# Order of the query tiles behind a head's compressed unit in the second attention of a decoder block

**Trace summary.** One profiled execution on the slowest core, in us unless ns is written; L12 is line 12 of the kernel. 1 busy time (PEld: TensorE's weight loads), 2 busy tenths in 40 slices (PEclk: granted clock), 3 DMA queues, 4 the chain that ended last, 5 costly groups with the idle time before them and its releaser, 6 DMA issues. The chain is left out here.

```text
span 2081.4 us, 27731 instructions
## 1 busy us (share of the span) xinstructions
PE 1829.3 (88%) x9200; PEld 1459.9 (70%) x9200; DVE 1232.3 (59%) x1986; ACT 995.7 (48%) x1352; POOL 296.9 (14%) x510
## 2 busy tenths in 40 slices
PE   1589999999999999799999899559999999999970
PEld 0368888988888888666666444348777778777760
DVE  4634445435463555355555322358888888888856
ACT  2124445435564464422111122137777777777754
POOL 0210000001110111100000011111222222222104
PEclk9879999998899998899999999769999999999995
DMA  7124112101010001265555421239999999999946
GB/s 276 29 61 183 33 41 62 32 11 31 1 32 11 11 1 32 90 183 151 152 151 152 182 92 49 106 119 359 399 399 398 398 398 399 399 399 398 398 179 245
DMA packets 238254, 366.49 MB, mean 176 GB/s; under 512 B 27330, under 2 KB 125642, under 8 KB 238034
## 3 DMA queue, kind: packets, MB, share of 16 engines
q1 hardware_dynamic: 224722, 315.52, 43.9%
q0 software_dynamic: 7200, 26.22, 3.4%
q10 hardware_dynamic: 6240, 23.60, 2.8%
HBM read 327.53 MB, written 37.78 MB: 176 GB/s over the span
## 5 line engine op out<-in xcount | busy, mean ns | idle before, releaser
L2237 DVE TENSOR_TENSOR w_lo<-room,w_hi 128x2048 fp32r<-128x2048 f32 x102 | 233.1, 2286 | 34.5 <-ACT w_hi L2135 34.5
L837 PE MATMUL at_O<-at_v,at_PT 128*128 128x64 f32 x1632 | 211.6, 276 | 0.1
L2135 ACT ACTIVATE w_hi<-room 128x2048 fp32r<-128x2048 f32 x102 | 195.1, 1913 | 26.6 <-DMA room<-in_w_exp_down_dram 21.2
L837 PEld LDWEIGHTS at_O<-at_v,at_PT 128*128 128x128 f32 x1632 | 205.5, 198 | 0.9 <-issue 0.5
L907 ACT ACTIVATE at_PT<-at_T 128x512 f32<-128x512 f32 (+3 forms) x227 | 109.4, 503 | 173.3 <-PE at_T L812 173.1
L2237 DVE TENSOR_TENSOR w_lo<-wup,w_hi 128x2048 fp32r<-128x2048 f32 x68 | 155.7, 2292 | 60.2 <-ACT w_hi L2135 60.2
L2135 ACT ACTIVATE w_hi<-wup 128x2048 fp32r<-128x2048 f32 x68 | 130.2, 1917 | 106.1 <-DMA wup<-in_w_exp_up_dram 84.7
L1077 DVE CUSTOM_DVE_ANT_0 at_X<-at_S,room 128x128 f32<-128x128 f32 (+3 forms) x192 | 138.7, 723 | 56.0 <-PE at_S L803 53.3
L958 ACT ACTIVATE at_X<-at_X,at_low 128x128 f32<-128x128 f32 (+3 forms) x192 | 143.0, 745 | 22.1 <-DVE at_low L1077 20.6
L812 PE MATMUL at_T<-ident,at_X 128*128 128x128 f32 x848 | 133.4, 283 | 15.7 <-ACT at_PT L907 5.2
L732 PE MATMUL at_S<-h_hi,mix_hi 128*128 128x512 f32 x352 | 139.0, 395 | 4.3 <-DVE mix_lo L997 4.3
(11 more groups left out here) (321 smaller groups left out, 3916.5 us busy)
## 6 DMA issues: line engine op xcount, KB each, us to landing
wup<-in_w_exp_up_dram SPq DMA_DIRECT2D x34, 2048.0 KB, 10.7
room<-in_w_exp_down_dram SPq DMA_DIRECT2D x34, 2048.0 KB, 11.2
wgate<-in_w_exp_gate_dram SPq DMA_DIRECT2D x17, 2048.0 KB, 11.6
room<-in_w_exp_gate_dram SPq DMA_DIRECT2D x17, 2048.0 KB, 11.6
expert_rows<-mod_ffn ACTq DMA_DIRECT2D x34, 512.0 KB, 6.2
mix_raw<-in_w_in_dram SPq DMA_DIRECT2D x32, 512.0 KB, 4.2
mg_wada<-in_w_ada_dram SPq DMA_DIRECT2D x32, 512.0 KB, 4.2
wada<-in_w_ada_dram SPq DMA_DIRECT2D x4, 2048.0 KB, 26.5
```

Of the source, the lines that this page charges most:

```text
L837: last = pe.matmul(out[:, 0:HD], a.PT[n % 2][:, off:off + P], v[:, 2 * ((u.k0 + off) // P) + b, :], start=(off == 0), stop=(off + P >= u.nk))
L2135: act.activation(w_hi[n][:, part], raw[:, part], ACT.Copy).then_inc(hi_done, 1)
L2237: dve.tensor_tensor(w_lo[n][:, part], raw[:, part], w_hi[n][:, part].bitcast(F32), ALU.subtract).then_inc(lo_done, 1)
```

**Timings so far.**

| | us |
|---|---|
| median of three runs | 2085.15 (2082.91 to 2086.67) |
| profiled execution | 2083.19 |
| its span | 2081.4 |
| TensorE busy in the span | 1829.3 (88%) |
| VectorE busy | 1232.3 (59%) |
| ScalarE busy | 995.7 (48%) |

**Computes.**

```python
def block(i):                                # 128 queries
    lc = q_block @ kc.T * scale - slopes * dc            # compressed keys (63 of them)
    oc = masked_softmax(lc, dc >= 0) @ vc
    ls = q_block @ ks.T * scale - slopes * ds            # selected keys: all 16 blocks of 64
    osel = masked_softmax(ls, ds >= 0) @ vs
    lw = q_block @ kwb.T * scale - slopes * dw           # window of 512 keys
    ow = masked_softmax(lw, mw) @ vwb
    return gb[..., 0:1] * oc + gb[..., 1:2] * osel + gb[..., 2:3] * ow
```

**Modification.** The tiles of the second attention come in another order; the first attention keeps `TILES`. The set of units is the same. Behind the compressed unit now stand the selected and window units of tile 7 (1024 and 640 keys) where those of tile 0 (128 and 128) stood, and a head ends with tile 3 (512 and 512 keys) where it ended with tile 4 (640 and 640). The engine that copies a chunk follows from the order, since `own` goes through the units in it.

```diff
 TILES = (0, 7, 1, 6, 2, 5, 3, 4)
+LARGE_FIRST = (7, 0, 6, 1, 5, 2, 4, 3)
...
                     self.units.append(Unit(pair, h, 0, CMP))
-                    self.units += [Unit(pair, h, i, br) for i in TILES for br in (SEL, WIN)]
+                    self.units += [Unit(pair, h, i, br) for i in LARGE_FIRST for br in (SEL, WIN)]
```

**Forecast.** The prediction took TensorE to set the pace in the second attention, where the change acts. Some 60% of its idle and clock losses, 7 us and 15 us, would go: 2085 - 22 = 2063 us, range 2048 to 2082.

**Effect.** The kernel now needs 0.55% less time.

| | before | after |
|---|---|---|
| median, us | 2084.61 (2082.91 to 2086.67, 4 runs) | 2073.20 (2072.55 to 2075.39, 4 runs) |
| profiled execution, us | 2083.19 | 2075.39 |
| its span, us | 2081.4 | 2073.6 |

The ratio is 0.9945, 95% interval 0.9928 to 0.9962: 11.4 us less by the medians, a little over half a per cent. The profiled execution of after is the longest of its four, so its span shows 7.8 us of that.

The account below looks back on a forecast made before the run.

Parts of the forecast that it names:

- TensorE sets the pace and loses time only around compressed units: Second attention: TensorE is busy in most stretches, losing time only around eight compressed units, one per head.
- Seven microseconds of idle time: TensorE around the second attention's compressed units: some 60% of 11.7 us idle over six stretches goes, 7 us.
- Fifteen microseconds of clock: Granted clock after the compressed units: some 60% of 25 us of full-speed work lost comes back, 15 us.
- 0.8 us of cover by tile 7's scores: Tile 7's four 512-wide score matmuls, ahead of the last transposes, cover about 0.8 us more at full clock.
- One eviction instead of two for the last window unit: Last window unit of a head: one eviction, so it should no longer queue for a transpose bank behind VectorE's compressed chain.
- The way to the other side: Tile 7's bias pass and exponential keep TensorE waiting, 1 us more idle per head, 8 + 7 us, 2100 us; slower 0.07.

**Why the prediction was about half right.**

The forecast was 2063 us, 22 us less, in a range of 2048 to 2082. The kernel took 2073.2 us, 11.4 us less: in the range, the way that was forecast, and half the size.

The eight heads of the second attention come in pairs, 4 to 7 (pairs 0 to 3 are the first attention's). The first head of a pair opens behind the pair's projections and is called pair-opening here, the other is the second. A loss of clock is given in us of full-speed work.

**The main cause** of the gain is that TensorE's granted clock no longer falls at the second heads of pairs 4 and 7. There VectorE had the 512-wide copy of tile 4's selected unit to do behind the compressed unit's four passes; TensorE waited 2.01 us for that PSUM bank, and then ran at half of its full clock for 14 to 17 us. With the old order kept and only this copy given to ScalarE, the 128-wide one to VectorE in return, the kernel took 2068.9 us against 2082.19 us on that chip (ratio 0.9934), as large a gain as the change's own 0.9945. In the change the copy is gone altogether: the head ends with tile 3, whose selected unit is one chunk that ScalarE copies, and TensorE goes on without a wait.

**TensorE sets the pace and loses time only around compressed units.** Right. Over the second attention the idle time fell from 18.8 to 11.5 us and the clock's loss from 27.1 to 20.0 us, and that stage became 11.9 us shorter.

**Seven microseconds of idle time.** Right in size, 7.4 us, but partly by luck: the forecast took 60% of the 11.7 us that it had found in six stretches, and the whole stage had 18.8 us of which 39% went, 5.0 us at the second heads and the rest at the pair-opening ones.

**Fifteen microseconds of clock.** This term was mis-sized: it came to 7.1 us. The forecast took one share, 60%, for all heads. In fact the four second heads gave back all of theirs, 15.4 us, and the four pair-opening heads, which had lost 11.6 us, lost 20.0 us after the change. That took some 8 us back out of 15.4; against another trace of the old order, in which the pair-opening heads lost 13.7 us, it is 6.

**Where it was taken back.** The forecast did not follow what tile 7 meets at a pair's start. There the finished pair's output passes through the same two transpose banks, and tile 7's window unit, with two chunks where tile 0's has one, waits 0.55 us for an output half that VectorE copied behind the compressed unit's combine. The clock falls after it. With that copy put ahead of the combine and nothing else altered in the changed kernel, the wait was gone at all four, the loss of clock at these heads fell from 20.0 to 4.9 us (the clock held at three of the four), and the kernel took 2057.18 us (ratio 0.9873). So the forecast of 22 us was within reach of the order; 2.2 us of waits, with the clock behind them, held 15 us back.

**0.8 us of cover by tile 7's scores.** Right in size, and enough by itself, but not needed once the head ends with tile 3. With the heads ending in tile 4 as before, the large copies back on VectorE at those two heads, and only tile 7 put first, the wait was 1.26 us where it had been 2.01, 0.75 us less, and the clock held: 2071.08 us (ratio 0.9946). With only the end of the head changed and tile 0 first the kernel took 2064.93 us (ratio 0.9918). Either half saves the two heads, all but 1.5 of 15.4 us, and in their traces the half with tile 7 first carries the loss at the pair-opening heads, 19.0 us of clock against 5.0 with the end alone.

**One eviction instead of two for the last window unit, so no queue for a transpose bank behind VectorE's compressed chain.** The queue was there and is gone, and that is the main cause above; but the copy that stood in it was the large one of the selected unit ahead of the window unit. With the old order and that copy given to ScalarE the window unit still had two evictions, and its wait fell from 2.01 to 1.06 us. VectorE's copy began 2.3 us after its transposes had ended, and ScalarE's copy of the neighbouring chunk 0.1 us after. The Trainium skill ("TensorE: Matmul & The Clock Gate", on engine queue depths) says that VectorE and ScalarE take their work strictly in order; the trace agrees, with that copy starting at 509.09 us, behind the pass of 508.48.

**The way to the other side**, tile 7's bias pass and exponential directly behind the chain, came in small: at the first head of pair 5 the 1024-wide pass (1.22 us) put off a copy that TensorE waited 0.38 us for, and a bank that ScalarE emptied only behind the exponential of tile 7's window unit cost 0.40 us. The two second heads that had kept the clock, those of pairs 5 and 6, kept it.

The Trainium skill ("TensorE: Matmul & The Clock Gate", on a second failure mode of the clock) tells of a kernel in which cycling through PSUM banks makes TensorE pause for short times and its clock swing between the two levels. This case agrees: 0.55 us waits for a bank, removed at four heads, gave back 15 us of clock.

**What to carry to other kernels.**

Where TensorE is the bound, price a short wait by the granted clock behind it and not by its length: each wait of 2 us was followed here by 14 to 17 us at half the full clock. Ask of each PSUM buffer which engine empties it and what stands ahead of that copy in the engine's own order; giving one copy to the other engine can be worth as much as a new order of the work. When an order changes, follow it through every kind of boundary, since a gain at one kind can be paid back at the next.

**What was unexpected of the hardware.**

The length of the wait alone does not say whether the clock falls. At the first head of pair 4 the kernel before and the one with only the end of the head changed run the same instructions up to there and wait the same 1.75 us. First the kernel before, then the other:

```profile
469.11 0.33 PE L812 MATMUL at_T<-ident,at_X 128*128 128x128 f32 x1 [1.75 <-DVE at_v L1027]
...
470.57 0.45 PE L800 MATMUL at_S<-at_kh,at_q 128*128 128x128 f32 x1
```

```profile
467.38 0.33 PE L813 MATMUL at_T<-ident,at_X 128*128 128x128 f32 x1 [1.75 <-DVE at_v L1028]
...
468.36 0.30 PE L801 MATMUL at_S<-at_kh,at_q 128*128 128x128 f32 x1
...
462.00:478.00 16.00, 13.65 (x105) 12.01 (x104) 10.35 (x31) 6.96 (x17) 1.70 (x9) 1.00 0.05 18
```

In the first the next scores take 0.45 us, and the clock of that head is down by 3.3 us of work; in the second they take 0.30 us, at a clock of 1.00. A third trace, of the old order with two copies swapped further on, has the same instructions and the same wait and fell like the first, by 3.3 us. The Trainium skill ("TensorE: Matmul & The Clock Gate", Part 1) says that the activity monitor behind the clock runs freely and does not start with the kernel, so that one kernel shows different numbers of slow matmuls from run to run. These three traces, in the middle of a kernel, are in keeping with that, but no run here shows that it is the reason.

So which heads keep their clock may differ from one execution to the next, and a single trace does not settle it. A long wait is not needed either: with only the end of the head changed, the second head of pair 4 lost 1.5 us of clock where TensorE idled 0.28 us. How far this makes up the 10 us between the four executions of that kernel is open: the fastest, 2058.47 us, and the slowest, 2068.25, have the same mean granted clock over the whole kernel, 0.946. The second heads of pairs 4 and 7, with waits of 1.06 and 1.26 us in place of 2.01, kept the clock in the one trace of either kernel.
